# 80 of 204 half units of weights as a stationary fp32 operand, alternating with split matmuls

### Which function is being tuned?

```python
h = _rmsnorm(x, norm_gain) @ w_in                       # fp32, D_MODEL 2048, w_in 2048 x 8448
u, z_a, q, k, v, z_b, g_a, g_b = split(h)               # 1024 1024 1024 128 128 1024 2048 2048
y_ssm, h_re, h_im = _s5(u, h0_re, h0_im, lam_re, lam_im, bb_re, bb_im, c_re, c_im, d_skip)
o = _band_attention(q, k, v, rel_table, sinks)          # decode: _cached_attention

g = gelu(y_ssm)
br_a = g * sigmoid(g @ w_glu + b_glu) * silu(z_a)       # w_glu 1024 x 1024
br_b = o * silu(z_b)
mixed = sigmoid(g_a) * (br_a @ w_out_a) + sigmoid(g_b) * (br_b @ w_out_b)   # 1024 x 2048 each
y = x + mixed @ w_o                                     # w_o 2048 x 2048
```

### Which lines change?

Weights now come in 204 half units (parts) of 128 x 1024, each with a DMA of its own, through 8 buffers of half the size (4 MB in place of 5). 80 of them (groups zb, gb, ob, and the half of w_o's columns called yo) are not split: they are the stationary operand in plain fp32, eight 128x128 tiles a part, with 80 token columns moving, and their result comes out transposed. Most alternate with a split part, matmul by matmul (`pair`). Gates `zb` and `gb`, and the sum `mixed`, are kept transposed, so the transposes of zb and the split of branch b go; half of y is stored transposed. The other 124 are split as before: 104 and 4 of kv with the weights moving, 16 of u. The first two u groups are computed first, as x arrives. The sums of squares of x come from matmuls with one column moving. The plans `ACT_AT` and `DVE_AT` say behind which part each small task of ScalarE and VectorE runs.

```diff
-RAWS, HIS = 5, 6
-
-
-IN_GROUPS = ["q0", "kv", "q1", "zb0", "zb1", "za0", "za1"]
-GATES = ["ga0", "ga1", "ga2", "ga3", "gb0", "gb1", "gb2", "gb3"]
-UNITS = []
-
-U_AT = (10, 13, 16, 19, 22, 25, 28, 31)
-
-UB_LAG = 7
-
-NATIVE = (42, 44, 46, 48, 50, 52, 54, 56, 58, 60)
...
+RAWS, HIS = 8, 6
+
+
+X_GROUPS = (["q0", "kv", "q1", "za0", "za1", "ga0", "ga1", "ga2", "ga3", "gl0", "gl1"]
+            + ["oa0", "oa1", "oa2", "oa3", "wo0", "wo1"])
+W_GROUPS = ["zb0", "zb1", "gb0", "gb1", "gb2", "gb3", "ob0", "ob1", "ob2", "ob3", "yo0", "yo1"]
+LENGTH = {n: 4 if n in ("kv", "gl0", "gl1") or n[:2] in ("oa", "ob") else 8 for n in X_GROUPS + W_GROUPS}
+
+
+RUNS = [("u", 2), ("xw", 14), ("u", 1), ("xw", 6), ("u", 1), ("xw", 3), ("u", 1), ("xw", 6), ("u", 1),
+        ("x", 3), ("u", 1), ("xw", 3), ("u", 1), ("x", 8), ("xw", 14), ("w", 4), ("xw", 10), ("x", 7),
+        ("xw", 16)]
+
+
+def order():
+    x, w = ([(n, j) for n in groups for j in range(LENGTH[n])] for groups in (X_GROUPS, W_GROUPS[:10]))
+    w += [("yo0", 0), ("yo1", 0)] + [("yo%d" % g, j) for g in range(2) for j in range(1, 8)]
+    parts, u = [("uu", j) for j in range(4)], 2
...
+PARTS = order()
+N_PARTS = len(PARTS)
+N_UNITS = N_PARTS // 2
+NATIVE = [i for i, (n, _) in enumerate(PARTS) if n in W_GROUPS]
+SPLIT = [i for i in range(N_PARTS) if i not in NATIVE]
...
+            def load_w(i):
+
+                if i >= RAWS:
+                    sy.wait_ge(w_used, i - RAWS + 1)
+                sy.dma_start(raw[i % RAWS][:], wts[i]).then_inc(w_loaded[i % RAWS], 16)
...
+            for i in range(4):
+                load_w(i)
+                load_x("B", xB, i)
+                load_x("A", xA, i)
...
+                nc.gpsimd.tensor_tensor(x_own[:, c], x_raw["B"][:, c, MAIN0:HALF],
+                                        part["gain"][:, c].unsqueeze(2).to_broadcast([P, 4, OWN]), ALU.mult).then_inc(x_joined, 1)
...
-            def whole(n):
-
-                name, k4 = UNITS[n]
-                pe.wait_ge(w_loaded[n % RAWS], 16 * (n // RAWS + 1))
-                pe.wait_ge(x_joined, 1)
-                if k4 == 0:
-                    pe.wait_ge(g_free, GROUPS.index(name) - 1)
...
-                    kt = 4 * k4 + j
-                    ins = mm(ps[0:OWN, bank_of(name), :], x_own[:, kt], raw[n % RAWS][:, WB * j:WB * j + WB],
-                             start=kt == 0, stop=kt == KT - 1)
-                    if j == 1:
-                        ins.then_inc(w_used, 1)
...
+            def both_first(k):
+
+                for p in (2 * k, 2 * k + 1):
+                    for m in range(2):
+                        i = 2 * k + m
+                        if p % 2 == 0:
+                            pe.wait_ge(w_split, i + 1)
+                        for b, t in ((1, "B"), (0, "A")):
+                            for kt in range(4 * p, 4 * p + 4):
+                                if m == 0:
+                                    pe.wait_ge(x_split, 8 * p + 4 * (t == "A") + kt % 4 + 1)
+                                ins = u_tiles((2, 4)[m], i, (kt,), ((b, t),))
+                        if p % 2:
+                            ins.then_inc(w_used, 1)
...
+            def x_mm(i, m):
+
+                name, j = PARTS[i]
+                kt, c = 2 * j + m // 3, WB * (m // 3)
+                wh, wl = weights(i, c, WB)
+                if name[:2] in ACTS:
+                    a, l = (t[:, kt] for t in ACTS[name[:2]])
+                else:
+                    a, l = x_hi["B"][:, kt, MAIN0:HALF], x_lo["B"][:, kt, MAIN0:HALF]
+                ins = mm(ps[0:OWN, bank_of(name), :], (a, l, a)[m % 3], (wh, wh, wl)[m % 3], start=kt == 0 and m % 3 == 0,
+                         stop=kt == KTS[name] - 1 and m % 3 == 2)
+                if m == 5:
+                    ins.then_inc(w_used, 1)
...
+            def w_begin(i):
+
+                name, j = PARTS[i]
+                g = W_GROUPS.index(name)
+                pe.wait_ge(w_loaded[i % RAWS], 16 * (i // RAWS + 1))
+                if j == 0:
+                    if g == 0:
+                        pe.wait_ge(x_joined, 4)
...
+            def w_mm(i, m):
+
+                name, j = PARTS[i]
+                if name[:2] == "ob":
+                    tile, kt, last, a = j, m, HT, brb
+                else:
+                    tile, kt, last, a = j // 2, 8 * (j % 2) + m, KT, mixed if name[:2] == "yo" else x_own
+                ins = mm(ps[:, bank_of(name), OWN * tile:OWN * tile + OWN], raw[i % RAWS][:, P * m:P * m + P], a[:, kt],
+                         start=kt == 0, stop=kt == last - 1)
+                if m == 7:
+                    ins.then_inc(w_used, 1)
...
+            def pair(i):
+
+                x_begin(i)
+                w_begin(i + 1)
+                for m in range(8):
+                    if m not in (2, 6):
+                        x_mm(i, (0, 1, 0, 2, 3, 4, 0, 5)[m])
+                    w_mm(i + 1, m)
...
+            def task_RS():
+
+                pe.wait_ge(sq_added, 6)
+                for c, (h, lo, n) in enumerate(R_TILES):
                     for k in range(4):
-                        ins = mm(ps[:, 4 + "AB".index(h), 0:HALF], ones[:], sq[i][:, k, :], start=i == parts[0] and k == 0,
-                                 stop=i == parts[-1] and k == 3)
+                        ins = mm(ps[0:n, 6, c:c + 1], sq[{"B": 0, "A": 4}[h]][:, k, lo:lo + n], ones[:, 0:1], start=k == 0,
+                                 stop=k == 3)
...
+            def gate_b(i):
+                act.wait_ge(wg_free, i + 3)
+                m = mixed[:, 4 * i:4 * i + 4].rearrange("p t n -> p (t n)")
+                A(m, m, ACT.Sigmoid).then_inc(gate_done, 1)
+
+            def gate_z(i):
+                act.wait_ge(wg_free, i + 1)
+                m = zb[:, 4 * i:4 * i + 4].rearrange("p t n -> p (t n)")
+                A(m, m, ACT.Silu).then_inc(zb_done, 1)
...
+            def gate_in(name):
+                i = int(name[-1])
+                dve.wait_ge(w_used, used(name))
+                dve.wait_ge(misc_free, TASK["RW"] + 1)
+                v.tensor_tensor((zb if name[0] == "z" else mixed)[:, 4 * i:4 * i + 4],
+                                ps[:, bank_of(name), 0:4 * OWN].rearrange("p (t n) -> p t n", n=OWN),
+                                rv[:, HALF + MAIN0:TOK].unsqueeze(1).to_broadcast([P, 4, OWN]), ALU.mult).then_inc(wg_free, 1)
...
+            def lo(i):
+
+                dve.wait_ge(w_hi_done, NTH[i] + 1)
+                v.tensor_tensor(w_lo[i % RAWS][:], raw[i % RAWS][:], w_hi[NTH[i] % HIS][:].bitcast(F32),
+                                ALU.subtract).then_inc(w_split, 1)
...
+            def mix_b(i):
+                name = "ob%d" % i
+                dve.wait_ge(w_used, used(name))
+                dve.wait_ge(gate_done, i + 1)
+                v.tensor_tensor(flat4(mixed, i), ps[:, bank_of(name), 0:4 * OWN], flat4(mixed, i),
+                                ALU.mult).then_inc(wg_free, 1)
...
+            def mix_add(i):
+                dve.wait_ge(misc_done, TASK["MT%d" % i] + 1)
+                dve.wait_ge(wg_free, W_GROUPS.index("ob%d" % i) + 1)
+                v.tensor_tensor(flat4(mixed, i), ps[:, 4 + i, 0:4 * OWN], flat4(mixed, i), ALU.add).then_inc(misc_free, 1)
...
+            for p in range(4):
+                x_rest("B", p)
+                lo(p)
+                dve.wait_ge(x_sq, p + 1)
+                x_rest("A", p)
...
+    def by_tile(w):
+
+        k, n = w.shape
+        return w.reshape(k // W, HT, P, n // P, P).transpose(3, 0, 2, 1, 4).reshape(n // P, k // W, P, PART)
...
```

More of the change, by code:

```diff
@@ L79 @@
[L79 to L91, removed]
@@ new lines @@
+LENGTH = {n: 4 if n in ("kv", "gl0", "gl1") or n[:2] in ("oa", "ob") else 8 for n in X_GROUPS + W_GROUPS}
[6 more added lines that the diff above has]
+    parts, u = [("uu", j) for j in range(4)], 2
+    for kind, count in RUNS[1:]:
+        for _ in range(count):
+            if kind == "u":
+                parts += [("u%d" % u, 0), ("u%d" % u, 1)]
+                u += 1
+            elif kind == "xw":
+                parts += [x.pop(0), w.pop(0)]
+            else:
+                q = {"x": x, "w": w}[kind]
+                parts += [q.pop(0), q.pop(0)]
+    assert not x and not w and u == HT
+    return parts
@@ new lines, with used @@
+PARTS = order()
[3 more added lines that the diff above has]
+SPLIT = [i for i in range(N_PARTS) if i not in NATIVE]
+NTH = {i: k for k, i in enumerate(SPLIT)}
+U7_FIRST = PARTS.index(("u7", 0))
+EARLY = sum(PARTS.index((n, 0)) < U7_FIRST for n in W_GROUPS)
+KTS = {n: 8 if n[:2] in ("gl", "oa") else KT for n in X_GROUPS}
+def used(name):
+    return 4 if name in ("u0", "u1") else 1 + max(i for i, part in enumerate(PARTS) if part[0] == name)
@@ L309, in load_ub @@
                                  ).then_inc(ub_loaded, 16)
[L311 to L315, removed]
+            for n in range(2, N_UNITS):
+                load_w(2 * n)
+                load_w(2 * n + 1)
```

(221 more changed lines are left out.)

576 lines of the change are left out of this document (196 added, 380 removed), and 29 rows, old and new, of tables (ACT_AT, DVE_AT, TASKS).

### What did one profiled run look like?

One profiled execution on the slowest core, in us unless ns is written; L12 is line 12 of the kernel. 1 busy time (PEld: TensorE's weight loads), 2 busy tenths in 40 slices (PEclk: granted clock), 3 DMA queues, 4 the chain that ended last, 5 costly groups with the idle time before them and its releaser, 6 DMA issues.

```text
span 483.7 us, 6870 instructions; the slowest of 8 cores (478.6 to 483.7 us)
## 1 busy us (share of the span) xinstructions
PE 431.7 (89%) x2664; PEld 304.6 (63%) x2664; DVE 404.6 (84%) x694; ACT 272.7 (56%) x372; POOL 25.0 (5%) x43
## 2 busy tenths in 40 slices
PE   0449999999999999999899969999998999999884
PEld 0227879879889898897566425434565655666442
DVE  3699988997679679679959999999987889999673
ACT  3887765452624506326787168533577486666561
POOL 2000000010110000004030000000000000000000
PEclk9968999999999999999899999999998999999998
DMA  8999993859869759767899674789999999999980
GB/s 201 333 329 322 222 306 116 232 173 211 242 171 254 171 140 251 184 171 224 169 318 295 215 251 175 261 240 313 294 318 316 329 339 337 335 344 339 318 303 14
DMA packets 27152, 121.83 MB, mean 252 GB/s; under 512 B 11072, under 2 KB 11392, under 8 KB 13856
## 3 DMA queue, kind: packets, MB, share of 16 engines
q1 hardware_dynamic: 24688, 113.62, 77.5%
q0 software_dynamic: 2432, 7.78, 6.1%
HBM read 117.36 MB, written 4.01 MB: 251 GB/s over the span
## 4 chain that ended last, share of the span: by engine, by line
PE 54%; DVE 24%; DMA 14%; issue 2%; ACT 2%; SPq 1%; POOL 1%; DVEq 0%; ACTq 0%; POOLq 0%
PE ps L393 45%; DMA raw<-in_wts 12%; DVE w_lo L936 11%; DVE t L917 6%; PE ps L413 4%; PE ps L479 2%; DMA u_scr<-ev 2%; PE ps L490 1%; ACT w_hi L672 1%; PE ps L530 1%; DVE H L917 1%; SPq L307 1%; POOL x_own L362 1%; DVE sp_x L917 1%; DVE mixed_b L1317 1%
## 5 line engine op out<-in xcount | busy, mean ns | idle before, releaser
L936 DVE TENSOR_TENSOR w_lo<-raw,w_hi 128x1024 fp32r<-128x1024 f32 x184 | 216.7, 1219 | 32.4 <-ACT w_hi L672 31.4
L672 ACT ACTIVATE w_hi<-raw 128x1024 fp32r<-128x1024 f32 x184 | 184.2, 1053 | 83.4 <-DMA raw<-in_wts 59.0
L393 PE MATMUL ps<-w_hi,x_hiB 128*80 128x512 f32 (+1 forms) x216 | 88.9, 412 | 34.9 <-DVE w_lo L936 34.8
L393 PE MATMUL ps<-w_lo,x_hiB 128*80 128x512 f32 (+1 forms) x216 | 84.6, 392 | 0.0
L393 PE MATMUL ps<-w_hi,x_loB 128*80 128x512 f32 (+1 forms) x216 | 84.6, 392 | 0.0
L393 PEld LDWEIGHTS ps<-w_hi,x_hiB 128*80 128x80 f32 x216 | 34.2, 158 | 56.6 <-DVE w_lo L936 26.9
L393 PEld LDWEIGHTS ps<-w_lo,x_hiB 128*80 128x80 f32 x216 | 34.1, 158 | 16.9 <-issue 2.8
L393 PEld LDWEIGHTS ps<-w_hi,x_loB 128*80 128x80 f32 x216 | 34.4, 159 | 14.9 <-issue 3.4
L393 PE MATMUL ps<-x_hiA,w_hi 128*128 128x264 f32 x128 | 36.8, 288 | 1.4 <-DVE w_lo L936 1.4
L393 PE MATMUL ps<-x_loB,w_hi 128*128 128x264 f32 x128 | 36.6, 286 | 0.0
L393 PE MATMUL ps<-x_hiB,w_lo 128*128 128x264 f32 x128 | 36.5, 285 | 0.0
(11 more groups left out here) (341 smaller groups left out, 646.5 us busy)
## 6 DMA issues: line engine op xcount, KB each, us to landing
raw<-in_wts SPq DMA_DIRECT2D x102, 1024.0 KB, 8.7
x_rawB<-in_xB SPq DMA_DIRECT2D x4, 528.0 KB, 14.1
x_rawA<-in_xA SPq DMA_DIRECT2D x4, 528.0 KB, 27.0
u_scr<-ev POOLq DMA_DIRECT2D x8, 264.0 KB, 6.3
ub<-u_scr SPq DMA_DIRECT2D x32, 66.0 KB, 6.0
f_scr<-fsb POOLq DMA_DIRECT2D x1, 1024.0 KB, 13.0
cst<-in_c_in POOLq DMA_DIRECT2D x1, 1024.0 KB, 11.5
bias<-f_scr POOLq DMA_DIRECT2D x2, 384.0 KB, 7.0
```

Source lines behind the costliest of these rows:

```text
L393: ins = mm(out, l, r, start=first and i == 0, stop=last and i == 2)
L672: A(w_hi[i % HIS][:], raw[n % RAWS][:, PART * h:PART * h + PART], ACT.Copy).then_inc(w_hi_done, 1)
L936: v.tensor_tensor(w_lo[n % RAWS][:, c], raw[n % RAWS][:, c], w_hi[i % HIS][:].bitcast(F32), ALU.subtract).then_inc(w_split, 1)
```

### What were the times without the change?

| | |
|---|---|
| measured time, two runs | 485.71 and 493.13 us, median 489.42 |
| time of the profiled execution | 485.81 us |
| its span | 483.7 us (cores 478.6 to 483.7) |
| granted clock, mean of each core | 0.971 to 0.979 |
| TensorE busy (PE) | 431.7 us, 89% |
| VectorE busy (DVE) | 404.6 us, 84% |
| ScalarE busy (ACT) | 272.7 us, 56% |
| TensorE's waits for `w_lo` | 44.0 us in 24 waits, the longest 14.0, at the start |
| moved by DMA | 121.83 MB, mean 252 GB/s |

### What did the forecast say?

Transfers were taken to bound the kernel late and VectorE around the scan. From the profiled 486 us, less 7 of TensorE's work, 18 of later idle time and 10 at the start: 451 us, 431 to 473 in 8 cases of 10.

### Faster or slower?

The edit cost 0.54% of the run time.

The changed kernel took 488.57 us (median of 38 runs; 486.05 to 519.94) against 488.15 us of the kernel before (37 runs). In some executions the cores of one die show a lower clock and the time is longer, so the ratio, 1.0054 with a 95% interval of 1.0035 to 1.0073, leaves them out, and the experiments are also read on cores 0 to 3 of their chip (the mean of the four cores, in the median of the executions). The kernel became half a per cent slower, where 451 us were forecast.

What follows compares the result with a forecast made beforehand.

Steps and rivals of the forecast that it cites:

- 18 us of TensorE's later idle time (behind 60 us) returned: In the scan stage and behind it: about 18 us of TensorE's idle time go once VectorE stops being the limit.
- VectorE is the limit: Around the scan VectorE was busy 19.46 of 20 us; sixty fewer halves take some 71 us from it, ending its limit.
- TensorE's work falls by 7 us: Over the whole kernel: weights 265 to 250 us, sums of squares about 7 less, alternating 15 more; net about 7 less.
- 0.3 us a pair for alternating: Where split and plain matmuls alternate on TensorE: changing forms may cost some 0.3 us a pair, 15 us in all.
- the load hides: In plain matmuls with stationary weights: four passes take 0.078 us and the weight load hides, so a half costs 1.3 us.
- the start: At the kernel's start: some 10 us of idle time go, as two u groups of 12 us each run while x arrives.
- The other side: In the plain passes: each pays its full weight load, TensorE gains 48 us, time about 495 us; any slower result 0.05.

### Why was the prediction wrong?

The forecast was 451 us: 7 us less of TensorE's work, 10 us less idle time at the start and 18 us less behind it, where VectorE was to stop being the limit. The measured time is half a per cent longer than before. Point by point:

- **Main cause that the kernel did not get faster: the room for weights.** The change keeps 8 half units of weights in SBUF, 4 MB, where the kernel before keeps 5 units, 5 MB; the forecast gave this no price, though it was named in the text on the change. With the megabyte given back (10 buffers, two rounded halves fewer) the changed kernel took 471.9 us, against 486.58 as it is, on the same chip: 14.7 us. It was then 15.1 us faster than the kernel before on cores 0 to 3 (464.8 against 479.9). The other way round, the kernel before with the same relief of VectorE (60 half units rounded and subtracted on 64 of their 1024 columns) lay 7.1 us under the kernel before with 5 MB, on one chip, and 8.7 us over it with 4 MB, on another (cores 0 to 3). The account that fits: transfers run ahead while TensorE is busy with u groups and small tasks, by as much as there is room; when it is full they slow down (207 GB/s from 100 to 120 us, 328 from 420 to 440), and the lost transfer time comes back as waiting. With 20 MB less to transfer TensorE's later idle time fell from 19.3 to 7.4 us.
- **Wrong step: 18 us of TensorE's later idle time (behind 60 us) returned.** It was 20.0 us in the mean of the cores before and 19.3 after, so 0.7 came back. The mechanism was there at half the size: with the relief alone, put into the kernel before, it was 10.0 us. The step failed in two ways. It took "the wait is for VectorE's half" as "VectorE is the limit", though that half waits in turn for ScalarE, which waited 59.0 us for weights to land; and it left out the lost megabyte, which took the 10 us back (24.0 us of idle time with the relief and 4 MB).
- **Wrong step: TensorE's work falls by 7 us.** It rose by 10.8 us (mean of the cores, distances): 6.5 on the weights (244.9 + 33.6 to 169.4 + 115.6), 2.5 on u, 1.8 on the rest. The forecast had the weights even and took its 7 us from the sums of squares alone. On the weights, the price of the plain form beside split matmuls was close: 0.08 us a pass and 0.3 us a pair for alternating were said, 1.6 us a part, and the timeline shows 2.9 us for a pair less 1.4 for its split half, 1.5. But the 0.3 us were counted as 15 us, for 50 pairs, and the kernel has 68, which makes 20; and the parts on their own were priced at 1.3 us and took 1.7 to 1.8.
- **Wrong within that step: "the load hides".** Between neighbouring passes it does not. With 128x128 weights a pass took 106 to 113 ns from start to start with 80 columns moving, and 112 ns with a single one (45.62 to 47.86 us, at the full clock; 213 at half). With 128x80 weights and a single column moving it took 72 ns (on the four cores, in three traces of the same code for the sums, whose clock was then full). So it is the number of weight columns that sets it. The sums of squares, with one column moving, therefore cost not about nothing but 7.0 us in the mean of the cores, in part at half the clock, against 6.7 us for the old ones with 264 columns.
- The Trainium skill, "TensorE: Matmul & The Clock Gate", section "LDWEIGHTS (loading the stationary operand)", gives a load P / 1.2 ns for P columns, whatever the rows, an estimate of 107 ns for 128 and 67 for 80. The traces nearly agree, with 112 and 72 ns from pass to pass where one column moves.
- **A cost that was not in the sum: the clock.** By the clock records of all cores TensorE was busy for 24.9 us with half the clock granted, in the mean, against 15.4 before. As a one-column pass took 213 ns there in place of 112, half of the difference is lost, about 5 us (an estimate), a part of the 10.8. On the slowest core the largest piece begins at 47.9 us and lasts 10.2 us. The windows of the changed kernel, with the granted clock as the third number from the end:

```profile
46.00:48.00 2.00, 2.00 (x19) 2.00 (x20) 1.79 (x14) 0.00 (x0) 0.00 (x0) 0.97 0.98 100
48.00:50.00 2.00, 2.00 (x11) 2.00 (x11) 1.82 (x15) 0.00 (x0) 0.00 (x0) 0.50 0.94 100
...
52.00:58.00 6.00, 6.00 (x28) 5.42 (x29) 0.40 (x1) 1.06 (x1) 0.00 (x0) 0.50 0.96 311
```

  TensorE is recorded as busy throughout, yet with one-column matmuls before and in the fall. With three quarters of them left out the clock fell in that stretch too (0.72 granted from 50 to 60 us on one core), though TensorE then also had 4.8 us of idle time there, so they are not shown to be the cause; that stays open.
- **Right step: the start.** Idle time up to 60 us went from 11.7 to 0.5 us in the mean of the cores, where 10 us were forecast: the two first u groups run while x arrives.
- **The other side.** The strongest way to a slower kernel was to be each pass paying its load in full, 495 us. With the matmuls of a pair one after the other that nearly happens, 106 ns a pass in the timeline; TensorE's work rose by 9 us, the idle time fell by 10, and the time was 484.48 us against 487.67 alternating (476.6 and 477.1 on cores 0 to 3). So this was not the way in which the time ended on the other side, and the alternation, the most visible part of the change, is worth nothing measurable with 4 MB of room. With 5 MB it was not tried.
- What is left with the room given back: in the mean core the forecast stands for 482.2 - 35 = 447.2 us, and the trace with 10 buffers, from another chip, has 465.9. Of the 18.7 us, 11.6 are TensorE's work (434.4 us, 4.6 more than before in place of 7 less), and 8.6 are idle time behind 60 us (10.6 us in place of 2); the start and the end took 1.5 less.

In the sum of the mean core: 11.2 us won at the start, 0.7 behind it, 10.8 lost in TensorE's work, 482.2 to 481.2 us. The slowest core, which is the one timed, went from 483.7 to 487.1 us, as the cores lie further apart.

### What carries over to other kernels?

Before a relief of one engine is priced, list what the change takes from the buffers of the stream that feeds all engines: here 1 MB less of room ahead cost 11 to 16 us (11 on cores 0 to 3 and 15 on the slowest core in the changed kernel, 16 in the relieved kernel before) and ate what came of taking 139 us of busy time from two engines. A wait for the last engine of a chain (transfer, rounding, subtraction) is no proof that this engine is the limit; taking its work away in the old kernel, and nothing else, prices the relief. And when work is taken out of an engine and the time stays, look at its idle time: if that rose by as much, the price is elsewhere.

### What did the runs show of the hardware that was not expected?

- A plain fp32 pass with 128x128 stationary weights took 106 to 113 ns from start to start behind another, be it with 80 columns moving or one, 72 ns with 128x80 weights and one column, and at half the clock 213 and 133 ns. Between split matmuls of 512 columns two such passes took 0.14 us, but the split matmul before them 0.27 us in place of 0.23, so two passes cost 0.18 us there and 0.21 or more on their own: part of the load is hidden, and part is not.
- The forecast's evidence for a hidden load, 7.6 us for 64 passes with 128 columns in the kernel before, 119 ns each, lay near this floor: a pass of 128 moving columns does not show whether the load or the columns set it.
- With half of the plain matmuls left out, TensorE's idle time behind 60 us rose by 28 us and the granted clock of the cores was 0.909 to 0.946, where the same kernel with all of them and fewer bytes to transfer had 0.934 to 0.985 on the same chip. The run with more waiting had the lower clock; it is a single execution, and that the waits are the reason is not shown.
